# First weights of layer 0 loaded as f32 into the places of late x tiles, cast on ScalarE and VectorE, squares two blocks ahead

**Profiler page.** How to read it: one execution, slowest core, us unless ns; L and a number is a source line. 1 busy time by engine, 2 the same in 40 slices (tenths; PEclk the granted TensorE clock), 3 DMA queues, 4 the chain that set the end, 5 groups by cost and what they waited for, 6 DMA issues and landing times.

```text
span 1842.6 us, 25427 instructions; the slowest of 8 cores (1837.9 to 1842.6 us)
## 1 busy us (share of the span) xinstructions
PE 1658.3 (90%) x8440; PEld 772.2 (42%) x8440; DVE 794.8 (43%) x1063; ACT 867.5 (47%) x1621; POOL 95.4 (5%) x101
## 2 busy tenths in 40 slices
PE   2687879999999999999999988786799999999998
PEld 1333434443344444444444444343344444444443
DVE  2436775444494143241432264656485233141322
ACT  1443657989894142151432547676785123131221
POOL 0100000000010000000000011111100000000000
PEclk9798989999999999999999998989799999999999
DMA  9899999999974445455454300002134454454632
GB/s 194 158 108 121 109 158 111 107 104 154 175 128 160 145 153 172 160 175 173 155 184 147 93 1 1 1 1 92 48 136 149 156 188 159 156 189 159 202 144 112
DMA packets 81041, 241.12 MB, mean 131 GB/s; under 512 B 7809, under 2 KB 51986, under 8 KB 62482
## 3 DMA queue, kind: packets, MB, share of 16 engines
q1 hardware_dynamic: 32322, 183.59, 30.2%
q0 software_dynamic: 48592, 55.89, 26.1%
HBM read 272.77 MB, written 61.34 MB: 181 GB/s over the span
## 4 chain that ended last, share of the span: by engine, by line
PE 75%; ACT 9%; issue 6%; DVE 5%; DMA 3%; SPq 0%; ACTq 0%; DVEq 0%
PE psum L860 24%; PE psum L829 21%; PE psum L765 4%; PE psum L668 3%; PE psum L748 3%; PE psum L943 3%; DMA x_tm<-x 2%; PE psum L803 2%; ACT arena L1062 2%; PE psum L703 2%; PE psum L893 2%; PE psum L907 2%; PE psum L596 1%; PE psum L655 1%; ACT arena L1235 1%
## 5 line engine op out<-in xcount | busy, mean ns | idle before, releaser
L829 PE MATMUL psum<-hT,wbuf 128*128 128x512 bf16 x2048 | 447.6, 380 | 1.7 <-DVE arena L1622 1.7
L860 PE MATMUL psum<-wbuf,mixT 128*128 128x512 bf16 x2048 | 443.3, 379 | 0.0
L860 PEld LDWEIGHTS psum<-wbuf,mixT 128*128 128x128 bf16 x2048 | 200.4, 98 | 241.6
L829 PEld LDWEIGHTS psum<-hT,wbuf 128*128 128x128 bf16 x2048 | 199.8, 98 | 239.6 <-issue 3.1
L1645 DVE TENSOR_TENSOR mixT<-ftmp 128x512 bf16<-128x512 f32 x256 | 176.3, 692 | 246.1 <-ACT ftmp L1256 246.0
L1256 ACT ACTIVATE ftmp<-psum 128x512 f32<-128x512 f32 x256 | 152.1, 598 | 261.9 <-PE psum L829 260.2
L1202 ACT ACTIVATE arena<-psum,ncum_p 128x512 bf16<-128x512 f32 (+1 forms) x320 | 172.4, 656 | 31.4 <-PE psum L748 13.6
L765 PE MATMUL psum<-arena,x_tm 128*128 128x512 bf16 (+1 forms) x320 | 111.6, 349 | 13.4 <-ACT arena L1202 10.4
L803 PE MATMUL psum<-wbuf,mixT 128*128 128x512 bf16 x512 | 118.8, 388 | 1.5 <-issue 1.5
L1273 ACT ACTIVATE arena<-psum 128x512 bf16<-128x512 f32 x32 | 19.1, 597 | 199.4 <-PE psum L860 199.4
L1630 DVE TENSOR_TENSOR arena<-psum,arena 128x512 f32<-128x512 f32 x32 | 22.1, 692 | 199.3 <-ACT arena L1273 199.3
(11 more groups left out here) (184 smaller groups left out, 1849.5 us busy)
## 6 DMA issues: line engine op xcount, KB each, us to landing
wbuf<-wsb SPq DMA_DIRECT2D x139, 1024.0 KB, 5.9
wsb<-w_up POOLq DMA_DIRECT2D x16, 1024.0 KB, 42.1
wsb<-w_dn POOLq DMA_DIRECT2D x16, 1024.0 KB, 48.3
x_tm<-x SPq DMA_DIRECT2D x28, 512.0 KB, 18.4
xsp<-x_tm SPq DMA_DIRECT2D x15, 512.0 KB, 11.8
x_tm<-xsp SPq DMA_DIRECT2D x15, 512.0 KB, 14.0
wsb<-w_in POOLq DMA_DIRECT2D x7, 1024.0 KB, 38.4
out<-x_tm POOLq DMA_DIRECT2D x12, 512.0 KB, 7.6
```

What stands on the lines that cost most here:

```text
L829: ins = e.matmul(banks[(2, 0, 1)[f % 3]][:, :], lhsT=wb(i)[:, c, tok(f % 4)], rhs=hT[:, c, blk(n)], start=(c == 0), stop=(c == 7))
L860: ins = e.matmul(banks[4 + t4][:, :], lhsT=uT[:, f, tok(t4)], rhs=wb(i)[:, f8, :], start=(fg == 0 and f8 == 0), stop=(fg == 3 and f8 == 7))
```

**Old kernel.**

| | us |
|---|---|
| median of 3 runs | 1848.22 (1847.68 to 1849.09) |
| profiled execution, span of the slowest core | 1842.6 |
| spans of the 8 cores | 1837.9 to 1842.6 |
| PE busy | 1658.3 (90%) |
| ACT busy | 867.5 (47%) |
| DVE busy | 794.8 (43%) |
| first PE instruction of the GLA scan, after the first stage | 146.49 |
| mean granted TensorE clock of the slowest core | 0.965 |

**Reference program.**

```python
h = rmsnorm(x, norm_w[0, 0])
proj = h @ w_in_even[0]
g_q, g_k, g_v, g_r, g_a, f_q, f_k, f_v, f_f = _split(proj, EVEN_SIZES)
out_a = gla_mixer(g_q, g_k, g_v, g_r, g_a, ...)   # log_sigmoid(g_a @ w_a_up + b_a), silu(g_r)
out_b = fox_mixer(f_q, f_k, f_v, f_f + fox_b_f)   # cumsum(log_sigmoid(f_f)) as a bias of the scores
mix = jnp.concatenate([out_a, out_b], axis=-1) @ w_out_even[0]
```

**Change tried.**

- The first half of LQK (g_q) and both halves of LR (g_r) are read as f32 by SyncE's queue into the places of x tiles 14/15, 12/13 and 10/11. ScalarE casts 896 of every 2048 columns to bf16, VectorE the other 1152. Tiles 10 to 15 of x are loaded after that.
- The second half of LQK (g_k), LV and LFV are still cast by the DMA on the GpSimd queue, but are issued once x tiles 0 to 7 have landed.
- x tiles 4 to 7 have a semaphore and a root each. The squares of blocks 2 and 3 are issued two blocks ahead of the block that they belong to.
- Both gates are computed by one group of 48 columns (8, a gap, 16) in place of two groups; the logarithms stand ahead of silu in ScalarE's order, and in the first block the four g_r groups stand ahead of the transposes of block 1.
- Semaphores that were set once are merged; this changes no order.

```diff
-FIRST = {LQK: 0, LR: 1024, LV: 512, LFV: 2576}
+FIRST_V = (512, 2576)
+FIRST_H = (0, 1024, 1280, 256)
...
+        def wh(i, h):
+            flat = wbuf[SLOT[i % 4]][:, :, :].rearrange("p k n -> p (k n)")
+            return flat[:, h * 2048:(h + 1) * 2048]
+
+        def wh8(i, h):
+            return wh(i, h).rearrange("p (k n) -> p k n", k=8)
+
+        WHALF = ((LQK, 0), (LR, 0), (LR, 1))
+        wraw = [x_tm[:, 14 - 2 * i:16 - 2 * i, :].rearrange("p a b -> p (a b)") for i in range(3)]
...
+        RBANK = [3, 4, 7, 0] + [3, 4] * 6
...
-                e.dma_start(out=x_tm[:, tt, :], in_=x_d[tok(tt), :]).then_inc(s_x0[tt] if tt < 4 and first else s_x[tt // 4], 16)
+                e.dma_start(out=x_tm[:, tt, :], in_=x_d[tok(tt), :]).then_inc(s_x0[tt] if tt < 8 and first else s_x[tt // 4], 16)
+
+            def raw_half(i):
+                e.dma_start(out=wraw[i], in_=whf_d[i]).then_inc(s_wf[i], 16)
 
             def x_away(n):
                 for tt in range(max(X0, 4 * n), 4 * n + 4):
@@ -389,14 +408,25 @@
 
             x_tile(0)
             norm_w(wpr0, 0, 0, "wpr")
-            for tt in range(1, 8):
+            raw_half(0)
+            for tt in range(1, 4):
+                x_tile(tt)
+            raw_half(1)
+            raw_half(2)
+            for tt in range(4, 8):
                 x_tile(tt)
             e.dma_start(out=idf[:, :], in_=consts_d[0:8, 0:8]).then_inc(S["small"], 16)
             e.dma_start(out=wa_f[0:17, :], in_=wa_aug_d[:, :]).then_inc(S["small"], 16)
             e.dma_start(out=fbf_p[:, :], in_=fbf_d[:, :]).then_inc(S["small"], 16)
             e.dma_start(out=gnw, in_=gnw_d[:, :]).then_inc(S["small"], 16)
-            for tt in range(8, NT):
+            for tt in range(8, 10):
                 x_tile(tt)
+            for i in (2, 1, 0):
+                if i == 2:
+                    sp.wait_ge(S["wca"], 3)
+                    sp.wait_ge(S["wcd"], 3)
+                for tt in range(14 - 2 * i, 16 - 2 * i):
+                    x_tile(tt)
             load(LFQ)
...
-            cast(LQK)
             e.dma_start(out=waf[:, :, :], in_=waf_d[:, :].rearrange("p (k n) -> p k n", k=8)).then_inc(S["fw"], 16)
-            cast(LR)
+            for tt in range(8):
+                pool.wait_ge(s_x0[tt], 16)
+            e.dma_start(out=wh(LQK, 1), in_=whf_d[3]).then_inc(w_at(LQK)[0], 16)
             cast(LV)
             cast(LFV)
-            for t4 in range(4):
-                pool.wait_ge(s_x0[t4], 16)
-            for n in range(1, NB):
+            for n in range(2, NB):
                 pool.wait_ge(s_x[n], 64)
...
+            def r_head(n, hd):
+                i = 4 * n + hd
+                pe.wait_ge(S["wca"], 2 + hd // 2)
+                pe.wait_ge(S["wcd"], 2 + hd // 2)
+                prev = [k for k in range(i) if RBANK[k] == RBANK[i]]
+                if prev:
+                    pe.wait_ge(S["gr"], prev[-1] + 1)
+                if RBANK[i] == 0:
+                    pe.wait_ge(S["tE"], n + 1)
+                for c in range(8):
+                    ins = e.matmul(banks[RBANK[i]][:, :], lhsT=wh8(LR, hd // 2)[:, c, tok(hd % 2)], rhs=hT[:, c, blk(n)], start=(c == 0), stop=(c == 7))
+                ins.then_inc(S["gp"], 1)
+
             for tt in range(4):
                 pre_tile(tt)
             for n in range(NB):
                 for pr in range(2):
-                    pe.wait_ge(*w_at(LQK))
+                    pe.wait_ge(S["wca"], 1)
+                    pe.wait_ge(S["wcd"], 1)
                     pe.wait_ge(S["he"], he_at(0, 0, n))
                     if n:
                         pe.wait_ge(S["tE"], n)
+                    if n == 1 and pr == 0:
+                        pe.wait_ge(S["gr"], 4)
                     for c in range(8):
-                        ins = e.matmul(banks[pr][:, :], lhsT=wb(LQK)[:, c, tok(pr)], rhs=hT[:, c, blk(n)], start=(c == 0), stop=(c == 7))
+                        ins = e.matmul(banks[pr][:, :], lhsT=wh8(LQK, 0)[:, c, tok(pr)], rhs=hT[:, c, blk(n)], start=(c == 0), stop=(c == 7))
                     ins.then_inc(S["gp"], 1)
                 pe.wait_ge(S["fw"], 16)
                 if n:
                     pe.wait_ge(S["gf"], n)
+                    pe.wait_ge(S["ga"], n)
                 for c in range(8):
-                    ins = e.matmul(banks[2][0:16, :], lhsT=waf[:, c, 0:16], rhs=hT[:, c, blk(n)], start=(c == 0), stop=(c == 7))
+                    ins = e.matmul(banks[2][0:48, :], lhsT=waf[:, c, :], rhs=hT[:, c, blk(n)], start=(c == 0), stop=(c == 7))
                 ins.then_inc(S["gp"], 1)
-                if n + 1 < NB:
+                if n and n + 1 < NB:
                     pre_tile(4 * n + 4)
                     pre_tile(4 * n + 5)
-                pe.wait_ge(*w_at(LR))
-                for hd in range(4):
-                    if hd == 2:
-                        if n:
-                            cum_transposes(n - 1)
-                        gla_a(n)
-                        if n + 1 < NB:
-                            pre_tile(4 * n + 6)
-                            pre_tile(4 * n + 7)
-                    if 4 * n + hd >= 2:
-                        pe.wait_ge(S["gr"], 4 * n + hd - 1)
-                    for c in range(8):
-                        ins = e.matmul(banks[3 + hd % 2][:, :], lhsT=wb(LR)[:, c, tok(hd)], rhs=hT[:, c, blk(n)], start=(c == 0), stop=(c == 7))
-                    ins.then_inc(S["gp"], 1)
-                for c in range(8):
-                    ins = e.matmul(banks[2][0:8, :], lhsT=waf[:, c, 16:24], rhs=hT[:, c, blk(n)], start=(c == 0), stop=(c == 7))
-                ins.then_inc(S["gp"], 1)
+                elif n == 0:
+                    r_head(0, 0)
+                gla_a(n)
+                if n:
+                    r_head(n, 0)
+                r_head(n, 1)
+                if n == 0:
+                    r_head(0, 2)
+                    r_head(0, 3)
+                    for tt in range(4, 8):
+                        pre_tile(tt)
+                else:
+                    cum_transposes(n - 1)
+                    if n + 1 < NB:
+                        pre_tile(4 * n + 6)
+                    r_head(n, 2)
+                    if n + 1 < NB:
+                        pre_tile(4 * n + 7)
+                    r_head(n, 3)
             cum_transposes(NB - 1)
...
+            def cast_half(i):
+                act.wait_ge(s_wf[i], 16)
+                e.activation(out=wh(*WHALF[i])[:, 0:896], in_=wraw[i][:, 0:896], func=AF.Copy).then_inc(S["wca"], 1)
+
             def x_in(n):
-                if n == 0:
-                    for tt in range(4):
+                if n < 2:
+                    for tt in range(4 * n, 4 * n + 4):
                         act.wait_ge(s_x0[tt], 16)
                         pre_squares(0, 0, tt, x_tm[:, tt, :], junk0[tt % 2])
                         pre_root(0, 0, tt, tt + 1)
+                        if tt == 0:
+                            cast_half(0)
                     return
                 act.wait_ge(s_x[n], 64)
                 for tt in range(4 * n, 4 * n + 4):
@@ -1094,27 +1150,31 @@
             e.activation(out=ys0[:, :], in_=ys0[:, :], func=AF.Square).then_inc(S["warm"], 1)
             act.wait_ge(S["warm"], 2)
             x_in(0)
+            cast_half(1)
+            cast_half(2)
             for n in range(NB):
-                if n + 1 < NB:
-                    x_in(n + 1)
-                for hd in range(4):
-                    act.wait_ge(S["gp"], 8 * n + 4 + hd)
-                    e.activation(out=mixT[:, hd, blk(n)], in_=banks[3 + hd % 2][:, :], func=AF.Silu).then_inc(S["gr"], 1)
+                act.wait_ge(S["gp"], 7 * n + 3)
+                act.wait_ge(S["gcon"], 2)
+                if n:
+                    act.wait_ge(S["scan"], n)
+                e.activation(out=lf, in_=banks[2][0:8, :], func=AF.Exp, scale=-1.0, bias=fbf_p[:, :]).then_inc(S["gf"], 1)
+                act.wait_ge(S["gf"], n + 1)
+                e.activation(out=lf, in_=lf, func=AF.Ln, bias=1.0).then_inc(S["lf1"], 1)
                 act.wait_ge(S["ap"], n + 1)
                 if n:
                     act.wait_ge(S["L"], n)
                 e.activation(out=E4, in_=two(0), func=AF.Exp, scale=-1.0).then_inc(S["tE"], 1)
                 act.wait_ge(S["tE"], n + 1)
                 e.activation(out=L_all[:, 4 * n:4 * n + 4, :].rearrange("p a b -> p (a b)"), in_=E4, func=AF.Ln, bias=1.0).then_inc(S["L"], 1)
-                act.wait_ge(S["gp"], 8 * n + 8)
-                act.wait_ge(S["fbn"], 1)
-                if n:
-                    act.wait_ge(S["scan"], n)
-                e.activation(out=lf, in_=banks[2][0:8, :], func=AF.Exp, scale=-1.0, bias=fbf_p[:, :]).then_inc(S["gf"], 1)
-                act.wait_ge(S["gf"], n + 1)
-                e.activation(out=lf, in_=lf, func=AF.Ln, bias=1.0).then_inc(S["lf1"], 1)
+                if n == 0:
+                    x_in(1)
+                for hd in range(4):
```

(128 more changed lines are left out.)

12 lines of the change are left out of this document (5 added, 7 removed).

**Outcome.** Faster: a run takes 1.5% less time than it did.

| | before | after |
|---|---|---|
| median, us | 1848.65 | 1821.44 |
| span of the profiled execution, slowest core | 1842.6 | 1819.6 |
| median span of the two dies | 1838.8, 1841.8 | 1814.0, 1813.9 |
| mean granted clock of that core | 0.965 | 0.964 |
| PE busy | 1658.3 (90%) | 1653.9 (91%) |

The ratio is 0.9846, with a 95% interval of 0.982 to 0.9872: the medians lie 27 us apart, where 41 were forecast. Executions in which one die ran at a clearly lower clock (one of 2064 us among them) are left out of all ratios here.

What follows compares the result with a forecast made beforehand. The prediction took the first stage to be bound by arrivals and the ScalarE and VectorE chain, TensorE being short only later. It summed 1848.2 - 25 (before block 1) - 16 (rounds and last block) = 1807 us, range 1797 to 1818.

Steps and rivals of the forecast that it cites:

- 25 were to come before block 1: First stage up to block 1's start: 25 us saved, with block 1 starting near 46 us instead of 70.70.
- 16 behind it: Rounds and last block of the first stage, behind block 1's start: 16 us more saved.
- six casts of about 1 us: First stage: the casts cost ScalarE and VectorE about 1 us each, six in all, mostly in waits.
- Tiles 4 to 7 at 30 us: Loads ahead of block 1: about 7.5 MB on the plain queue take 25 us, x tile 7 lands at about 30.
- Block 1 at 46 us: Small constants hold VectorE's part of block 0 until about 33; after squares, scales and transposes block 1 starts near 46.
- 19 to 20 us a round, with 3 us lost in block 1: Rounds take 19 to 20 us instead of 27.04; block 1 loses 3 us as block 2's squares await tiles 8 to 11.
- The squares ahead remove the wait of 5.76 us: In a round: issuing the squares ahead removes the wait of 5.76 us at 81.91.
- The last block ends without its gate chain of 5.89 us: End of the first stage: the last block no longer has its gate chain of 5.89 us at 146.00.
- The stages behind keep their length: After the first stage: length unchanged, as weights for later stages are converted from about 60 us on as before.
- The other side: Blocks 0 and 1: halves and casts delay them by the queue's gain, later stages wait; about 1853 us; chance of slower 0.02.

**Why the prediction was right or wrong.**

The forecast was 1807 us with a range of 1797 to 1818; measured were 1821.44 against 1848.65. The direction was right, the gain (27 us) was two thirds of the 41 forecast. Of these 41, 25 were to come before block 1 and 16 behind it; in the medians of the cores the first stage gave 20.3 and 5.8. A round is the time from the start of one block's g_q matmuls to the next block's. The forecast's own terms for the part behind block 1 (two rounds of 19 to 20 us instead of 27.04, 3 us lost, 5.89 gained) make 17 to 19 us, not 16; six casts of about 1 us were named there without a price.

**Main cause of the measured outcome.** The first stage, which ended at 145.9 us, ends at 119.8 (medians of the cores), and the rest keeps its length. Two parts make this. One is the DMA: fewer bytes are cast by it ahead of x, so tiles 4 to 7 are there at 33.55 us instead of 49.26 (slowest cores). With only that, done in part in the old kernel (the DMA casts of the two weights LV and LFV put behind x tiles 0 to 7), block 1 started 12.9 us earlier and the kernel took 1834.97 us instead of 1846.66. The other is the rest of the change: with the DMA casts put back to the start in the changed kernel, block 1 started only 2.5 us earlier than before, but the rounds of blocks 1 and 2 and the last block took 19.0, 23.3 and 16.2 us instead of 27.2, 27.2 and 21.6, and the kernel took 1826.55 us, 20 us less than before. Together they give 27 us and not 32, since moving x ahead made a new wait: it brings block 1 forward by 17.8 us and gives 10.5 of them back in the round of block 1 (29.5 us instead of 19.0), which waits for block 2's tiles. Within the rest, the new order with both gates in one group is the likely source, but it was not run with the old loads: that share is argued from the traces, not shown.

**Tiles 4 to 7 at 30 us, worked out from 7.5 MB at some 300 GB/s: nearly right.** GpSimd, which waited for tiles 0 to 7, was released at 33.55. With only the DMA casts of LV and LFV held back in the old kernel, x tiles 4 to 7 on SyncE's queue came at 36.0 us instead of 48.0 (medians of the cores). The page "DMA: Bandwidth & Descriptors" of the Trainium skill says, in its section "Issuing engines are not separate DMA queues", that transfers started from different engines run on the same 16 DMA engines and interleave. The traces agree with it by these 12 us.

**Block 1 at 46 us: 49.6.** The small constants came at 34.3 (33 was forecast). The term mis-sized was the chain behind them (squares, scales and transposes of four tiles), 13 us by forecast and 16.2 on the slowest core (34.34 to 50.58): ScalarE's gate logarithms run ahead of the first of the four squares, which starts at 39.84, and each tile takes 1.6 to 1.8 us from there on. 20.3 us were saved, not 25.

**"19 to 20 us a round, with 3 us lost in block 1": this step failed.** The 3 us were the price put on the wait for x tiles 8 to 11 of block 2. In the round of block 1, which took 29.5 us, the loss was not 3 us but some 9. ScalarE waited 8.38 us for block 2's tiles, and behind TensorE's gap of 8.16 us the 16 g_r matmuls ran at the lower clock, 6.15 us instead of 3.63. I had priced the queue by its bytes and not asked when the places of tiles 10 and 11 become free. They did at 37.4 us, since VectorE's last cast stood behind the constants, though its data had landed by 27.3; and from 33.6 us on the three DMA casts on GpSimd's queue ran beside the late tiles. With that one cast moved ahead of the constants the round took 20.7 us, the scan started at 110.7 instead of 119.8, and two executions took 1812.56 and 1813.08 us; a third took 1823.15, with two cores at a lower clock. With the DMA casts held back until tiles 8 to 11 were there the round took 20.8, and with both 20.1. So neither cause alone would have made the wait.

**"The squares ahead remove the wait of 5.76 us": failed too; it is the other half of the price of a round.** The wait is TensorE's, ahead of the next block's transposes. The change calls the squares two blocks ahead, but in ScalarE's order those of blocks 2 and 3 stand where they stood, directly behind the gate copy two blocks before their own; only what follows them, silu before and the gate logarithms now, has changed places. The squares of block 3 start at 82.54, 1.3 us after g_q of block 2; before, those of block 2 started at 75.53, 4.8 us after g_q of block 1. Those 3.5 us are close to the 3.4 us that the round of block 2 gained (27.2 to 23.8), which is read from the traces and was not tried alone. VectorE still waited 8.26 us for the root and TensorE 3.47 us for the transposes. With the squares of block 3 put earlier, between two silus of block 1, the round took 17.0 us at a clock of 1.00 instead of 0.78: the 19 to 20 us were within reach, but not by this change. The forecast priced the wait alone and not the clock behind it.

**"The last block ends without its gate chain of 5.89 us": right.** The last block went from 21.6 to 16.2 us, 5.4 less.

**"The stages behind keep their length": right.** 1696 us before and 1698 after, from the first instruction of the scan to the end.

**The other side did not come.** It was that the f32 halves and their casts, ahead of x, delay blocks 0 and 1 as much as the queue gains, for about 1853 us. The casts cost ScalarE 0.95 us and VectorE 0.75 us each, and block 0 started 5.7 us earlier, not later. With the DMA casts put back to the start, block 0 did start 7 us later than in the old kernel (38.5 against 31.5), so holding them back is what kept this rival away. And a part of it came true for block 2: a cast that stood behind another wait in VectorE's order kept SyncE's queue from going on.

**What to carry to other kernels.**

When a transfer borrows the place of a later one, what counts is less the cast (0.74 us here) than the moment at which the place is free again (37.4 us instead of some 28): put the cast as early in the engine's order as its data allows, ahead of waits that have nothing to do with it. Bringing the first block forward pays only as far as the next block's data comes forward too; price each round by the last arrival that it needs. And "ahead" in the source is worth what it moves in the engine's own order: compare start times with those of the work it is to hide behind.

**What the runs showed of the hardware.**

A gap of TensorE cost about as much again by the clock as by itself. The round of block 2 in the changed kernel had a gap of 3.47 us ahead of the transposes and kept TensorE busy for 19.24 of 23.80 us at a granted clock of 0.78. With the squares moved and the gap gone, the same instructions took 15.45 of 17.00 us at 1.00. So 3.0 us of the gain are idle time and 3.8 us are the clock. The levels seen in the g_r groups are full speed (2.4 GHz, 16 matmuls in 3.6 us) and half of it (1.2 GHz; all 16 at half would take 7.2 us by an estimate from that row, and 6.2 were measured, so a part of them ran at full speed again). The page "TensorE: Matmul & The Clock Gate" of the Trainium skill says in Part 1 that the throttled state is the default and that activity releases it; the rows agree as far as the fall behind the gap goes (0.78 in the round with it, 1.00 without).

A third level was seen on pairs of neighbouring cores. In the changed kernel with the DMA casts held back until x tiles 8 to 11 were there, cores 2 and 3 were granted 0.81 from 110 to 200 us while the others had 1.00. The windows view of core 2 and of core 0, same execution:

```profile
core 2: us, PE busy (x) PEld busy (x) DVE busy (x) ACT busy (x) POOL busy (x), PEclk, DMA share, GB/s
110.00:200.00 90.00, 84.25 (x512) 40.05 (x511) 59.88 (x149) 42.18 (x102) 5.86 (x7) 0.81 1.04 110
```

```profile
core 0: us, PE busy (x) PEld busy (x) DVE busy (x) ACT busy (x) POOL busy (x), PEclk, DMA share, GB/s
110.00:200.00 90.00, 80.66 (x573) 42.80 (x583) 68.71 (x179) 49.80 (x120) 5.86 (x7) 1.00 1.02 110
```

In the same 90 us the trace of core 2 has 512 matmuls and that of core 0 573. Those two cores ended at 1820.7 and 1817.5 us, the other six at 1805.2 to 1811.7, with mean clocks of 0.956 against 0.966 to 0.971. It was seen, by mean clocks of 0.949 to 0.961, in 3 of 3 executions of that kernel, 1 of 3 with VectorE's cast moved, 2 of 4 with both edits and 1 of 4 with the squares moved, and in none of those counted of the kernel before and of the changed one. Whether an earlier, denser start of the cores brings it on stays open.
